# A compression layer in four 32-column tiles, and stationary rows at multiples of 128 bytes

### Which function is being tuned?

```python
def compress(t, pos_emb, w1, w2):
    b, s, d = t.shape                                  # 1, 256, 64
    m = (s - CMP_LEN) // CMP_STRIDE + 1                # 15
    idx = jnp.arange(m)[:, None] * CMP_STRIDE + jnp.arange(CMP_LEN)[None, :]
    blocks = t[:, idx] + pos_emb.astype(t.dtype)
    hid = jax.nn.gelu(blocks.reshape(b, m, CMP_LEN * d) @ w1)     # (15, 2048) @ (2048, 256)
    return hid @ w2                                               # (15, 256) @ (256, 64)

kc = compress(k_cmp, cmp_pos[0], cmp_w1[0], cmp_w2[0])
vc = compress(v_cmp, cmp_pos[1], cmp_w1[1], cmp_w2[1])

def swiglu(h, w_gate, w_up, w_down):
    return (jax.nn.silu(h @ w_gate) * (h @ w_up)) @ w_down
```

### What does the change do?

The 16 products of hidden(v) go in turn to four groups of 32 columns of TensorE, each with its own 32 output partitions. The stationary blocks are padded with zeros from 15 to 32 columns, and stand in the buffer of sbT. ScalarE copies the four partial sums, and a product with the matrix fold (ones where the partition modulo 32 equals the column) adds and transposes them at once; gelu is applied after it. In the FFN and in the expert stage a buffer of 64 bytes is put first, and small buffers are moved, so that f_hi, f_lo, sel_hi, sel_lo, eT_hi and eT_lo begin at multiples of 128 bytes.

```diff
-            blk = mb("blk", [P, 2, CMP_C, CMP_M])
+            fold = mb("fold", [P, CMP_M])
...
+            mb("ffn_to_line", [P, 16])
             f_silu = mb("f_silu", [P, 512])
...
+            mb("moe_to_line", [P, 16])
             pick = mb("pick", [P, 2, TT, P])
...
-            prod = mb("prod", [P, 2, TT, EXPERTS])
-            slot = mb("slot", [P, 2, TT])
-            off = mb("off", [P, 2, TT])
-            off_low = mb("off_low", [P, 2, TT])
-            to_slot = mb("to_slot", [P, 2, TT], I32)
             sel_hi = mb("sel_hi", [P, KC, P], F32R)
...
-        hid_c = scr[0:CMP_M, 1536:2048].rearrange("p (v c) -> p v c", v=2)
+        hid_c = scr[:, 1536:2048].rearrange("p (v c) -> p v c", v=2)
+        blk = sbT[:, :, :].rearrange("p a (b m) -> p (a b) m", m=32).rearrange("p (v c) m -> p v c m", v=2)
...
+            step(nc.gpsimd.tensor_tensor(fold[:, :], ident[:, 0:CMP_M], ident[:, 32:32 + CMP_M], ALU.add))
+            step(nc.gpsimd.tensor_tensor(fold[:, :], fold[:, :], ident[:, 64:64 + CMP_M], ALU.add))
+            nc.gpsimd.tensor_tensor(fold[:, :], fold[:, :], ident[:, 96:96 + CMP_M], ALU.add).then_inc(fold_ready, 1)
...
+                pool.wait_ge(z_done, L + 1)
+                nc.gpsimd.memset(blk[:, :, :, CMP_M:32], 0.0).then_inc(blk_padded, 1)
...
-                    nc.scalar.activation(hid_c[:, v, :], psum[0:CMP_M, 2 + v, 0:256], ACT.Gelu_apprx_tanh).then_inc(hc_ready, 1)
+                    nc.scalar.activation(hid_c[:, v, :], psum[:, 2 + v, 0:256], ACT.Copy).then_inc(hc_ready, 1)
...
-                                         ACT.Copy).then_inc(hcT_ready, 1)
+                                         ACT.Gelu_apprx_tanh).then_inc(hcT_ready, 1)
...
                     for c in range(CMP_C):
-                        last = M.matmul(psum[0:CMP_M, 2 + v, 0:256], blk[:, v, c, :], w1[:, c, :], start=c == 0, stop=c == CMP_C - 1)
+                        g = c % 4
+                        last = M.matmul(psum[32 * g:32 * g + 32, 2 + v, 0:256], blk[:, v, c, :], w1[:, c, :],
+                                        start=c < 4, stop=c >= CMP_C - 4)
                     last.then_inc(ck_done, 1)
...
-                        last = M.transpose(psum[:, 2 + v, 16 * a:16 * a + CMP_M], hid_c[:, v, a * P:(a + 1) * P], ident[0:CMP_M, 0:CMP_M])
+                        last = M.matmul(psum[:, 2 + v, 16 * a:16 * a + CMP_M], hid_c[:, v, a * P:(a + 1) * P], fold[:, :], start=True, stop=True)
...
                 pe.wait_ge(blk_ready, L + 1)
+                pe.wait_ge(blk_padded, L + 1)
+                pe.wait_ge(fold_ready, 1)
```

More of the change, by code:

```diff
@@ L155, in hybrid_trunk @@
             slot_no = mb("slot_no", [P, P])
+            prod = mb("prod", [P, 2, TT, EXPERTS])
+            slot = mb("slot", [P, 2, TT])
+            off = mb("off", [P, 2, TT])
+            off_low = mb("off_low", [P, 2, TT])
+            to_slot = mb("to_slot", [P, 2, TT], I32)
             rw = mb("rw", [P, KC, EXPERTS])
@@ L200, in hybrid_trunk @@
         small_T, small_T_ready = sem("small_T"), sem("small_T_ready")
+        fold_ready, blk_padded = sem("fold_ready"), sem("blk_padded")
         blk_ready, ck_done, hc_ready, hcT_done, hcT_ready, kc_done, kc_ready = (
@@ L407, in _ @@
                                     base=-31, pattern=[[P, TT], [-16, CMP_M]], channel_multiplier=1).then_inc(consts, 1)
+            pool.wait_ge(consts, 1)
+            step(nc.gpsimd.tensor_tensor(fold[:, :], ident[:, 0:CMP_M], ident[:, 32:32 + CMP_M], ALU.add))
+            step(nc.gpsimd.tensor_tensor(fold[:, :], fold[:, :], ident[:, 64:64 + CMP_M], ALU.add))
+            nc.gpsimd.tensor_tensor(fold[:, :], fold[:, :], ident[:, 96:96 + CMP_M], ALU.add).then_inc(fold_ready, 1)
             pool.dma_start(rope_sb[:, :, :, :], rope.rearrange("(t p) (a b) -> p t a b", p=P, a=3)).then_inc(rope_landed, 16)
@@ L876, in _ @@
                         pos = posT[rows, 32 * L:32 * L + 32].rearrange("p (v c) -> p v c", v=2)[:, :, 8 * c8:8 * c8 + 8]
-                        last = V.tensor_tensor(blk[rows, :, 8 * c8:8 * c8 + 8, :], src, bc(pos, 3, CMP_M), ALU.add)
+                        last = V.tensor_tensor(blk[rows, :, 8 * c8:8 * c8 + 8, 0:CMP_M], src, bc(pos, 3, CMP_M), ALU.add)
                 last.then_inc(blk_ready, 1)
```

### Where does the old version spend its time?

One profiled execution on the slowest core, in us unless ns is written; L12 is line 12 of the kernel. 1 busy time (PEld: TensorE's weight loads), 2 busy tenths in 40 slices (PEclk: granted clock), 3 DMA queues, 4 the chain that ended last, 5 costly groups with the idle time before them and its releaser, 6 DMA issues.

```text
span 1622.6 us, 22132 instructions
## 1 busy us (share of the span) xinstructions
PE 1570.6 (97%) x8564; PEld 1335.5 (82%) x8564; DVE 1181.7 (73%) x816; ACT 1023.0 (63%) x809; POOL 93.2 (6%) x99
## 2 busy tenths in 40 slices
PE   7999999999999998999999999999999999999996
PEld 6989889999897987887887887887887887887884
DVE  4554654544563575888888888888888888888895
ACT  4646543433564555777777777777777777777773
POOL 2100310000110032000000000000000000000100
PEclk9999999999999999999999999999999999999998
DMA  9663375564755344999999999999999999999992
GB/s 336 200 199 107 125 272 182 183 192 130 256 162 189 118 141 160 386 388 342 389 389 340 390 381 348 382 391 345 381 389 347 390 384 343 390 384 342 398 395 85
DMA packets 222196, 472.59 MB, mean 291 GB/s; under 512 B 7773, under 2 KB 61045, under 8 KB 222128
## 3 DMA queue, kind: packets, MB, share of 16 engines
q1 hardware_dynamic: 215408, 447.61, 76.4%
q0 software_dynamic: 6720, 24.06, 4.2%
HBM read 460.91 MB, written 11.01 MB: 291 GB/s over the span
## 4 chain that ended last, share of the span: by engine, by line
PE 89%; DVE 5%; ACT 3%; DMA 1%; issue 1%; POOL 1%; DVEq 0%; SPq 0%; ACTq 0%
PE psum L265 28%; PE psum L267 27%; PE psum L266 27%; DVE w_lo L255 2%; PE psum L1290 2%; PE psum L1585 2%; ACT w_hi L248 1%; DMA raw<-in_w_in 1%; POOL gates L455 1%; DVE hn L807 1%; ACT y_e L735 1%; PE psum L1525 0%; PE psum L1336 0%; PE psum L1517 0%; ACT eT_hi L757 0%
## 5 line engine op out<-in xcount | busy, mean ns | idle before, releaser
L255 DVE TENSOR_TENSOR w_lo<-raw,w_hi 128x2048 fp32r<-128x2048 f32 (+1 forms) x424 | 964.9, 2283 | 248.1 <-ACT w_hi L248 245.9
L248 ACT ACTIVATE w_hi<-raw 128x2048 fp32r<-128x2048 f32 (+1 forms) x424 | 807.0, 1906 | 280.3 <-PE psum L267 265.4
L265 PE MATMUL psum<-w_hi,sel_hi 128*128 128x512 f32 x896 | 358.0, 400 | 9.7 <-DVE w_lo L255 7.3
L267 PE MATMUL psum<-w_hi,sel_lo 128*128 128x512 f32 x896 | 350.7, 391 | 0.0
L266 PE MATMUL psum<-w_lo,sel_hi 128*128 128x512 f32 x896 | 350.5, 391 | 0.0
L265 PE MATMUL psum<-xT_hi,w_hi 128*128 128x256 f32 (+1 forms) x800 | 230.4, 288 | 9.6 <-DVE xT_lo L815 8.5
L267 PE MATMUL psum<-xT_hi,w_lo 128*128 128x256 f32 (+1 forms) x800 | 228.1, 285 | 0.0
L266 PE MATMUL psum<-xT_lo,w_hi 128*128 128x256 f32 (+1 forms) x800 | 228.0, 285 | 0.0
L265 PEld LDWEIGHTS psum<-w_hi,sel_hi 128*128 128x128 f32 x896 | 168.4, 188 | 49.7 <-DVE w_lo L255 12.6
L267 PEld LDWEIGHTS psum<-w_hi,sel_lo 128*128 128x128 f32 x896 | 168.2, 188 | 37.8
L266 PEld LDWEIGHTS psum<-w_lo,sel_hi 128*128 128x128 f32 x896 | 168.5, 188 | 33.8
(11 more groups left out here) (277 smaller groups left out, 1347.2 us busy)
## 6 DMA issues: line engine op xcount, KB each, us to landing
raw<-in_moe_w_gate SPq DMA_DIRECT2D x112, 1024.0 KB, 7.3
raw<-in_moe_w_up SPq DMA_DIRECT2D x112, 1024.0 KB, 7.0
raw<-in_moe_w_down SPq DMA_DIRECT2D x112, 1024.0 KB, 7.2
raw<-in_w_in SPq DMA_DIRECT2D x36, 1024.0 KB, 6.0
raw<-in_ffn_w_gate SPq DMA_DIRECT2D x10, 1024.0 KB, 5.4
raw<-in_ffn_w_up SPq DMA_DIRECT2D x10, 1024.0 KB, 5.7
raw<-in_ffn_w_down SPq DMA_DIRECT2D x10, 1024.0 KB, 4.9
gates<-in_cmp_w POOLq DMA_DIRECT2D x4, 2048.0 KB, 10.6
```

What stands on the lines that cost most here:

```text
L248: nc.scalar.activation(w_hi[0:parts, u % SPLIT, 0:n], raw[0:parts, u % RAW, 0:n], ACT.Copy).then_inc(hi_ready, 1)
L255: nc.vector.tensor_tensor(w_lo[0:parts, u % SPLIT, 0:n], raw[0:parts, u % RAW, 0:n], w_hi[0:parts, u % SPLIT, 0:n].bitcast(F32), ALU.subtr ...
L265: nc.tensor.matmul(o, lhs[0], rhs[0], start=start, stop=False)
L267: return nc.tensor.matmul(o, lhs[1], rhs[0], start=False, stop=stop)
```

### What were the times without the change?

| | before |
|---|---|
| median of 3 runs | 1629.12 us |
| lowest and highest | 1624.7 and 1629.38 us |
| the profiled execution's own time | 1624.31 us |
| its span in the profile | 1622.6 us |
| mean granted clock of TensorE | 0.992 |
| TensorE busy (PE) | 1570.6 us, 97% |
| weight loads busy (PEld) | 1335.5 us, 82% |
| VectorE, ScalarE, GpSimd busy | 1181.7, 1023.0, 93.2 us |
| share of TensorE in the chain that ended last | 89% |

### What was expected?

TensorE was taken to set the pace in the mixer stages. Terms of -20.0 (overlap), +1.2 (folding) and +1.0 us (waits) gave some 18 us off 1629.1: likeliest 1611 us, range 1602 to 1620 us.

### What happened to the run time?

New time over old: 0.9832, so faster.

The kernel got faster: 1598.87 us in the median of 4 runs (1598.28 to 1602.16) against 1626.91 us of 4 runs (1624.35 to 1629.38). The ratio is 0.9832, with a 95% interval from 0.9808 to 0.9856, which is 23 to 31 us less. The forecast was 1611 us with a range of 1602 to 1620 us: the way was right, the size was not.

A forecast was written before the change was run, and what follows sets the result against it.

The forecast's parts named there:

- the pace of a tile: Compression's first layer: four column groups start a pass every 0.055 to 0.075 us, likeliest 0.065; 8.3 us instead of 28.3.
- it was on the path: Compression's first layer: TensorE sets the pace, with no idle time before it, on the chain that ended last.
- the folding costs 1.2 us: Way back after the compression's first layer: sixteen fp32 folding passes take 2.4 us against 1.2 for the transposes, plus 1.2 us.
- 1 us of new waits: Four shortened compression stretches: ScalarE, VectorE and GpSimd keep their speed, so small waits open, about 1 us in all.
- The moved buffers I count as nothing.: Moved buffers, including the stationary sel_hi and f_hi: their new placement was given no time in the sum.
- the row that it looked at: Weight loads: sel_hi and f_hi, 64 bytes off a line, take 188 ns; xT_hi, on one, takes 190 ns.

### Why was the prediction right in its direction and wrong in its size?

**The main cause of the measured outcome: the four column groups of TensorE overlap.** The 16 products of the compression's first layer went in turn to four groups of 32 columns instead of one after the other into one sum. The compression's first layer fell from 28.3 us busy to 7.7 us. With all 16 products in one group of 32 columns, padding and buffers unchanged, it was 28.4 us again, so the 20.7 us come from sending neighbours to different groups. Each group by itself is no faster: it gets a pass every 0.24 us, where one group alone took one every 0.222. The tiles without the new placement of the stationary buffers gave 22.0 us (1606.93 against 1628.89 us, ratio 0.9861, 0.9846 to 0.9876).

**Right: the pace of a tile.** The forecast took 0.065 us a pass, from an attention step in which two groups of 64 columns had started a pass every 0.10 us, and came to 20.0 us. (It called them 128*64 tiles; the row has 15 partitions, 15*64, so it was a further analogy than it said, and it held.) Measured: 0.060 us, 20.6 us. "Tiles operate independently: Different tiles can execute LdWeights and Matmul in parallel", says the Trainium skill, TensorEngine Tiling (Array Packing), Key Properties; the trace agrees, with 7.7 us for four groups against 28.4 for one, and 3.7 against 13.8 us for their weight loads.

**Right: it was on the path, and the folding costs 1.2 us.** TensorE had waited for nothing ahead of these products. The folding, a product that adds the four partial sums and transposes them, takes 2.5 us where the transposes took 1.2.

**Wrong in size: 1 us of new waits.** None opened: the wait for ScalarE ahead of the folding is 1.0 us where it had been 0.9. Instead TensorE reached the first attention scores at 61.0 us and not at 63.7. The eight traces with the matrix of the folding product have them at 60.7 to 62.2 us, the two without it at 63.5 and 63.7. In the latter TensorE waits 1.2 and 1.5 us for a first weight unit, and GpSimd issues the 2 MB load of the compression's weights at 6.7 us instead of 7.6. The clock up to there does not explain it: it was 0.95 in the two late starts, 0.97 in the changed kernel and 0.94 in the tiles alone, which start at 61.8 us. That the later load lets the first units land sooner is argued, not tested.

**The step that failed: "The moved buffers I count as nothing."** The change also moved the stationary buffers of the two SwiGLU stages (f, sel and eT) from 64 to 128 bytes past a multiple of 256, and the forecast gave this no term in its sum. The placement alone gave 8.7 us (1620.21 against 1628.89 us, ratio 0.9945, 0.9932 to 0.9959). In the traces 6.7 us of it are the expert stage: 949.5 us from its first to its last transpose in both kernels with the old placement, 942.7 to 943.1 in the four with the new one and unchanged eT. The dense layer's products give some 0.4 us more. The rest of the 8.7 us has no place in the traces; the interval of 7 to 11 us reaches down to it.

The step failed by the row that it looked at. It compared durations of weight loads, 188 ns for rows that start off a multiple of 128 bytes (sel_hi, f_hi) and 190 ns for rows that start on one (xT_hi), and the former are 188 ns after the change too. What moved is the distance from one product's start to the next, by 1.7 ns of 229. In an expert stage of 4032 products, with TensorE busy 99% of the time, that is 6.7 us. A difference under 1% can't be read from a few records, but it can from the busy time of a group of 896: 350.5 us before, 349.2 after.

The change's own rule, multiples of 128 bytes, is not what helped either. With eT at a multiple of 256 the stage took 950.7 us, longer than with eT 64 past one (945.7 us); all buffers 32 bytes further on took 964.6 us. The place that the change came upon, 128 past a multiple of 256, is the best of the five tried; why, is open. That the change gained by it is luck of the place: its rule would have taken a multiple of 256 as gladly.

The sum, then: 22.0 us by the tiles and 8.7 us by the placement make 30.7 us, measured each alone; both together were timed at 28.0 us, with an interval of 23 to 31. The two were measured against a kernel before of 1628.89 us (nine runs) and the change against 1626.91 us (four runs, two of them at 1624.35 and 1624.70); against 1628.89 it would be 30.0. The forecast of 18 us lacked the 6.7 to 8.7 us of the placement, took off 1 us for waits that did not come, and lacked a start that was 1.3 to 3.0 us earlier. What the tiles gave is seen best beside the trace of the placement alone, which has the old compression and a mean clock of 0.988 against 0.989. The changed kernel's span is 21.9 us shorter, with 19.6 in the two stretches with the compression, 2.5 at the start, and some 0.2 us the other way in the rest.

### What carries over to other kernels?

An fp32 product with 15 stationary columns left room here for three more beside it. Where the stationary columns are 32 or fewer, try sending neighbours in turn to four column groups, and let one product with a folded identity add the four sums (2.5 us here, against 1.2 for plain transposes). The turn matters: blocks of four products in one group gave back half of the gain (18.4 us busy against 7.7).

Where TensorE is busy nearly all the time, the address of a stationary buffer is worth a try, but as a scan in steps of 32 or 64 bytes within 256, with two cuts of the trace at fixed points as the measure, not by a rule of multiples. Those cuts repeated within 0.4 us here, while whole times of one kernel scattered by 2 to 5 us.

### What did the runs show of the hardware that was not expected?

- A stationary row's place within 256 bytes changes the distance between fp32r products of 512 columns. Per product and against 128 past a multiple of 256: +2.2 ns at 64 (eT moved by 192 bytes), +5.9 ns at 0, +6.1 ns at 192, +5.4 ns at 160 (all expert buffers), each place from one run. The durations of the weight loads stay at 188 to 189 ns in all of them.
- With eT alone at 64 past a multiple of 256 the cost stands with eT_hi (393 and 394 ns) and eT_lo, in the same place, has none (389 ns). In the kernel before, with eT at the same address and the other buffers of the stage at 64 too, the three products share it evenly (393, 391 and 392 ns against 391, 389 and 390), and the sum is the same.
- Column groups overlap even where four successive products share one: 18.4 us instead of 28.4 for the same 128 passes, with mostly 5 to 6 records in 0.25 us in the middle and 1 to 4 at the start.
